# Opening modulation rows in pairs of groups, with 1024-column weight rows, and ten groups beside the first feed-forward

## What was changed

The opening makes eight groups as four pairs. A chunk is now one block of 128 rows by 1024 columns, so each row read from memory has 4 KB instead of 2 KB; a pair takes eight chunks. The first four chunks are issued right behind the loads of x and c, ahead of the barrier that ends the first block. The rows of a pair are evicted in one instruction and turned while the next pair is made. The squares of x, before in the first and the last group, come two to a pair. The opening is unrolled, without a loop. The first feed-forward takes ten groups instead of eleven: its first trip has none, and does its first three tiles together, block of h by block of h, as the other feed-forwards do that begin with a plain trip.

```diff
-    MOD_FIRST = GROUPS - FT // 2
+    MOD_FIRST = GROUPS - (FT // 2 - 1)
+    MOD_PAIRS = MOD_FIRST // 2
...
         if l == 0:
-            ffn1 = ([Gates('f1i0', n0, 0, MOD_FIRST, 0, 0)], [Gates('f1i1', n1, 0, MOD_FIRST + n0, 0, n0)])
+            ffn1 = ([Gates('f1i0', 1, 0), Gates('f1j0', n0 - 1, 2, MOD_FIRST, 0, 0, 'after plain')],
+                    [Gates('f1i1', n1, 0, MOD_FIRST + n0 - 1, 0, n0 - 1)])
...
+    def mod_weights(g, k):
+        return io['mod_w'][0:1, k * P:(k + 1) * P, g * 1024:(g + 1) * 1024].rearrange("a k n -> k (a n)")
...
             sp.dma_start(pages[:, 0:1], io['page_table'].rearrange("b (p a) -> (b p) a", a=1)).then_inc(rows_in, 16)
+            for k in range(4):
+                sp.dma_start(stage[:, k, :], mod_weights(0, k)).then_inc(stage_full[k], 16)
+            vectors(sp, 0)
...
                 if l == 0:
-                    mod_group(0)
-                    vectors(0, vrow0)
-                    with sp.Fori(1, MOD_FIRST) as g:
-                        mod_group(g)
+                    for g in range(MOD_PAIRS):
+                        for k in range(4 if g == 0 else 0, KD):
+                            load(chunk('mod', k, g, 8), mod_weights(g, k).unsqueeze(1))
...
+                def mod_pair(g):                                    # ScalarE
+                    for k in range(KD):
+                        split(chunk('mod', k + 2, g, 8))
+                        if g == 0 and k == 3:
+                            act.wait_ge(vec_turned, 1)
+                            nc.scalar.activation(vecT[:], PS[:, 3, 1, 0:124], ACT.Copy).then_inc(vec_ready, 1)
+                        if k % 4 == 1:
+                            square(xT[:, 2 * g + k // 4, :], 2 * g + k // 4)
+                    act.wait_ge(chunk_used, 8 * g + 8)
+                    if g:
+                        act.wait_ge(rows_turned, g)
+                    nc.scalar.activation(modrows[:], PS[0:2 * NC, 2 * (g % 2), :, :], ACT.Copy).then_inc(ev_a, 1)
...
+                def pair_turned(g):                                 # TensorE
+                    pe.wait_ge(ev_a, g + 1)
+                    if g >= 2:
+                        pe.wait_ge(ev_d, g - 1)
+                    for q in range(8):
+                        last = mm(PS[:, 1, g % 2, q * NC:(q + 1) * NC], modrows[:, q // 4, q % 4 * P:(q % 4 + 1) * P], sel18[:])
+                    last.then_inc(rows_turned, 1)
+
+                def mod_pair(g):
+                    for k in range(KD):
+                        ch = chunk('mod', k, g, 8)
+                        pe.wait_ge(lo_done, ch.number(1))
+                        if k == 0 and g >= 2:
+                            pe.wait_ge(ev_a, g - 1)
+                        for w in (w_hi, lows(ch)):
+                            for half in range(2):
+                                last = mm(PS[:, 2 * (g % 2), half, :], c_st[:, k, :], w[:, ch.slot, half * 512:(half + 1) * 512],
+                                          start=(k == 0 and w is w_hi), stop=(k == KD - 1 and w is not w_hi))
+                        last.then_inc(chunk_used, 1)
...
+                        if k == 2 and g:
+                            pair_turned(g - 1)
...
+                def mod_pair(g):                                    # VectorE
+                    for k in range(KD):
+                        split(chunk('mod', k + 2, g, 8))
+                        if k == 4 and g:
+                            pair_added(g - 1)
```

More of the change, by code:

```diff
@@ L93, in build @@
     GROUPS = 9 * DM // 512
-    MOD_FIRST = GROUPS - FT // 2
+    MOD_FIRST = GROUPS - (FT // 2 - 1)
+    MOD_PAIRS = MOD_FIRST // 2
+    assert MOD_FIRST == 2 * MOD_PAIRS
     class Gates:
@@ L106, in gate_phases @@
         n0, n1 = FH[0] // 2, FH[1] // 2
-        own, ahead = n0 + n1, n0 - 1 + n1
+        ahead = n0 - 1 + n1
         if l == 0:
-            ffn1 = ([Gates('f1i0', n0, 0, MOD_FIRST, 0, 0)], [Gates('f1i1', n1, 0, MOD_FIRST + n0, 0, n0)])
+            ffn1 = ([Gates('f1i0', 1, 0), Gates('f1j0', n0 - 1, 2, MOD_FIRST, 0, 0, 'after plain')],
+                    [Gates('f1i1', n1, 0, MOD_FIRST + n0 - 1, 0, n0 - 1)])
         else:
             left = GROUPS - ahead - (n0 - 1)
-            mods = own + (l - 1) * GROUPS + ahead
+            mods = ahead + (l - 1) * GROUPS + ahead
             ffn1 = ([Gates('f1i0', 1, 0), Gates('f1j0', n0 - 1, 2, ahead, l, mods, 'after plain')],
@@ L116, in gate_phases @@
         if l < L - 1:
-            mods = own + l * GROUPS
+            mods = ahead + l * GROUPS
             ffn2 = ([Gates('f2i0', 1, 0), Gates('f2j0', n0 - 1, 2, 0, l + 1, mods, 'after plain')],
@@ L124, in mods_added @@
     def mods_added(l):
-        return 1 + FT // 2 + l * GROUPS
+        return 1 + FT // 2 - 1 + l * GROUPS
     OUT_PAIRS = (1, 0, 2, 3)
@@ L139, in build @@
         for name, chunks, elems, ea, ed in (
-                [('mod', 4 * MOD_FIRST, BLK, MOD_FIRST, MOD_FIRST)] * (l == 0) +
+                [('mod', 8 * MOD_PAIRS, BLK, MOD_PAIRS, MOD_PAIRS)] * (l == 0) +
                 in_phases(segments[1][0]) + [('f1o0', 16, FH[0] // 2 * P, 8, 0)] +
@@ L271, in build @@
     cTf = over("cTf", [P, KD, NC], ffn0 + (TT + 3) * DM * 4)
-    vrow0 = over("vrow0", [P, P], ffn0)
-    vrow1 = over("vrow1", [P, P], arena0 + TOK * 4)
+    vrow = over("vrow", [P, P], arena0 + TOK * 4)
+    modrows = over("modrows", [2 * NC, 2, 512], arena0 + 2 * TOK * 4)
     yrow = over("yrow", [P, TT, DM], h_at)
@@ L444, in sem, with vectors @@
         return sems[name]
+    stage_full = [sem(f"stage_full{s}") for s in range(4)]
+    vec_in = sem("vec_in")
+    def mod_weights(g, k):
+        return io['mod_w'][0:1, k * P:(k + 1) * P, g * 1024:(g + 1) * 1024].rearrange("a k n -> k (a n)")
+    def vectors(sp, l):
+        for at, name, n in ((0, 'norm_pre', 24), (24, 'norm_post', 24), (48, 'mod_b', 72), (120, 'ssm_d', 4)):
+            v = io[name][bass.ds(l, 1)]
+            v = v.rearrange("a j (k p) -> (a j k) p", p=P) if len(v.shape) == 3 else v.rearrange("a (k p) -> (a k) p", p=P)
+            sp.dma_start(vrow[at:at + n, :], v).then_inc(vec_in, 16)
     with nc.Block() as block:
@@ L538, in _ @@
             own(nc.vector.tensor_scalar(pagef[:, 1:2], pagef[:, 0:1], 1.0, None, ALU.add))
-    stage_full = [sem(f"stage_full{s}") for s in range(4)]
     hi_done, lo_done, chunk_used = sem("hi_done"), sem("lo_done"), sem("chunk_used")
@@ L544, in build @@
     act_own, dve_own = sem("act_own"), sem("dve_own")
-    vec_in, vec_turned, vec_ready = sem("vec_in"), sem("vec_turned"), sem("vec_ready")
+    vec_turned, vec_ready = sem("vec_turned"), sem("vec_ready")
     rows_copied, rows_turned = sem("rows_copied"), sem("rows_turned")
@@ L706, in pair @@
                             sp.wait_ge(x_ready, (N + 2) * KD)
-                            vectors(l + 1, vrow1)
+                            vectors(sp, l + 1)
                     each(sp, s.trips, pair, last=False)
@@ L904, in scalar @@
                     split(chunk('mod', 1))
[L905 to L908, removed]
+                    for g in range(MOD_PAIRS):
+                        mod_pair(g)
                 def y_std(n):
@@ L955, in body @@
                             act.wait_ge(chunk_used, chunk(phase, 7, i, per).number(1))
-                            act.wait_ge(rows_turned, i + (MOD_FIRST + s.mods_before))
+                            act.wait_ge(rows_turned, i + (MOD_PAIRS + s.mods_before))
                             nc.scalar.activation(modrow[:], PS[0:2 * NC, 3, 0, :], ACT.Copy).then_inc(rows_copied, 1)
@@ L1318, in turn_rows @@
                     last.then_inc(rows_turned, 1)
[L1320 to L1323, removed]
+                def pair_turned(g):
[16 more added lines that the diff above has]
+                        last.then_inc(chunk_used, 1)
+                        if k == 2 and g == 0:
                             pe.wait_ge(vec_in, 64)
-                            nc.tensor.transpose(PS[:, 3, 1, 0:124], vrow0[0:124, :], ident[0:124, 0:124]).then_inc(vec_turned, 1)
-                    pe.wait_ge(ev_a, g + 1)
-                    turn_rows(0)
+                            nc.tensor.transpose(PS[:, 3, 1, 0:124], vrow[0:124, :], ident[0:124, 0:124]).then_inc(vec_turned, 1)
+                        if k == 2 and g:
+                            pair_turned(g - 1)
                 if l == 0:
[L1330 to L1334, removed]
+                    for g in range(MOD_PAIRS):
+                        mod_pair(g)
+                    pair_turned(MOD_PAIRS - 1)
                 token_tiles = [slice(t * P, (t + 1) * P) for t in range(TT)] + [slice(TOK - P, TOK)]
@@ L1468, in trip @@
                             pe.wait_ge(vec_in, 64 * (l + 2))
-                            nc.tensor.transpose(PS[:, 3, 1, 0:124], vrow1[0:124, :], ident[0:124, 0:124]).then_inc(vec_turned, 1)
+                            nc.tensor.transpose(PS[:, 3, 1, 0:124], vrow[0:124, :], ident[0:124, 0:124]).then_inc(vec_turned, 1)
```

(20 more changed lines are left out.)

## What the kernel has to compute

```python
mod = jax.nn.silu(c) @ mod_w + mod_b            # c: 9 rows of 1024; mod_w: 1024 x 9216 in each layer
sh0, sc0, gt0, sh1, sc1, gt1, sh2, sc2, gt2 = jnp.split(mod[:, None, :], 9, axis=-1)
h = modulate(rmsnorm(x, norm_pre[0]), sh0, sc0)
x = x + 0.5 * gt0 * rmsnorm(swiglu(h, ffn1_in, ffn1_out), norm_post[0])   # ffn1_in: 1024 x 5632
```

## The kernel as it stood

| | before |
|---|---|
| median of 3 runs | 3036.16 us (3030.32 to 3038.61) |
| the profiled execution's own time | 3037.65 us |
| its span in the trace | 3035.9 us |
| PE busy | 2889.0 us (95%) |
| DVE busy | 1691.7 us (56%) |
| ACT busy | 1194.6 us (39%) |
| POOL busy | 366.7 us (12%) |
| DMA, mean over the span | 107 GB/s |

### Profiler output for the unedited kernel

The page is one execution under the profiler, slowest core; times in us unless marked ns, Lnnn a source line. Parts: engine busy times, 40 slices in busy tenths (PEclk is TensorE's granted clock), DMA queues, the critical chain, the costliest instruction groups (busy, mean ns, idle before and its releaser), DMA issues.

```text
span 3035.9 us, 55826 instructions
## 1 busy us (share of the span) xinstructions
PE 2889.0 (95%) x21932; PEld 2699.1 (89%) x21932; DVE 1691.7 (56%) x3431; ACT 1194.6 (39%) x2027; POOL 366.7 (12%) x426
## 2 busy tenths in 40 slices
PE   6899999899999989999999999998999999999998
PEld 4899999899877689999999999998997767999997
DVE  4443346887869475424474424378878774632234
ACT  5532333545444244323334323245353532522222
POOL 2200000314115101000000000011240430100000
PEclk8999999899999999999999999989999999899999
DMA  7443443412223333434434434233222143332322
GB/s 241 136 150 102 135 152 97 132 50 63 57 76 111 114 108 119 149 101 144 131 92 132 137 101 151 86 103 104 56 60 65 62 132 114 89 97 75 106 72 67
DMA packets 452495, 324.21 MB, mean 107 GB/s; under 512 B 25113, under 2 KB 403345, under 8 KB 451546
## 3 DMA queue, kind: packets, MB, share of 16 engines
q1 hardware_dynamic: 446906, 296.60, 32.6%
q0 software_dynamic: 5408, 25.17, 2.5%
HBM read 310.48 MB, written 11.24 MB: 106 GB/s over the span
## 4 chain that ended last, share of the span: by engine, by line
PE 75%; DVE 16%; ACT 3%; issue 3%; DMA 2%; POOL 1%; SPq 0%; another core or an unknown queue 0%; ACTq 0%; DVEq 0%; POOLq 0%
PE PS L1303 75%; DVE lo_over L1942 1%; DVE score L2474 1%; DVE best L2473 1%; DMA stage<-in_mod_w 1%; DVE W L2404 1%; DMA stage<-in_w_branch_attn 1%; DVE score L2464 1%; DVE counting L2211 1%; PE PS L1511 1%; DVE xT L2031 1%; DVE E L2157 0%; DVE cand L2157 0%; DVE tmpn L2029 0%; DVE sm L2157 0%
## 5 line engine op out<-in xcount | busy, mean ns | idle before, releaser
L1303 PE MATMUL PS<-h_hi,w_hi 128*128 128x260 f32 (+1 forms) x4000 | 836.7, 291 | 32.3 <-POOL h_lo L2857 25.6
L1303 PE MATMUL PS<-h_lo,w_hi 128*128 128x260 f32 (+1 forms) x4000 | 812.8, 285 | 0.0
L1942 DVE TENSOR_TENSOR lo_apart<-stage,w_hi 128x1024 fp32r<-128x1024 f32 (+2 forms) x448 | 493.3, 1135 | 473.4 <-ACT w_hi L856 468.9
L1303 PEld LDWEIGHTS PS<-h_hi,w_hi 128*128 128x128 f32 (+1 forms) x4000 | 627.8, 191 | 81.8 <-issue 63.5
L1303 PEld LDWEIGHTS PS<-h_lo,w_hi 128*128 128x128 f32 (+1 forms) x4000 | 624.2, 191 | 0.0
L1303 PE MATMUL PS<-h_hi,lo_apart 128*128 128x260 f32 x2816 | 569.6, 284 | 0.0
L856 ACT ACTIVATE w_hi<-stage 128x1024 fp32r<-128x1024 f32 (+3 forms) x586 | 541.3, 954 | 51.1 <-DMA stage<-in_mod_w 17.4
L1303 PEld LDWEIGHTS PS<-h_hi,lo_apart 128*128 128x128 f32 x2816 | 437.3, 190 | 0.0
L1303 PE MATMUL PS<-hid_lo,w_hi 128*128 128x260 f32 x1408 | 284.3, 283 | 0.0
L1303 PE MATMUL PS<-hid_hi,w_hi 128*128 128x260 f32 x1408 | 283.9, 283 | 0.0
L1303 PE MATMUL PS<-hid_hi,lo_apart 128*128 128x260 f32 x1408 | 283.4, 283 | 0.0
(11 more groups left out here) (432 smaller groups left out, 4046.0 us busy)
## 6 DMA issues: line engine op xcount, KB each, us to landing
stage<-in_ffn_in SPq DMA_DIRECT2D x176, 512.0 KB
stage<-in_mod_w SPq DMA_DIRECT2D x144, 512.0 KB
stage<-in_w_in SPq DMA_DIRECT2D x72, 512.0 KB
stage<-in_ffn_out SPq DMA_DIRECT2D x64, 384.0 KB
stage<-in_ffn_out SPq DMA_DIRECT2D x64, 320.0 KB
stage<-in_w_out SPq DMA_DIRECT2D x16, 512.0 KB
x_hold<-xT SPq DMA_DIRECT2D x2, 2080.0 KB
xT<-x_hold SPq DMA_DIRECT2D x2, 2080.0 KB, 8.7
```

The source lines that it names most:

```text
L1303: return nc.tensor.matmul(out, lhsT, rhs, start=start, stop=stop)
L1942: nc.vector.tensor_tensor(lows(ch)[:, ch.slot, 0:ch.elems], stage[:, ch.slot, 0:ch.elems], w_hi[:, ch.slot, 0:ch.elems].bitcast(FP32), ALU ...
```

## Timing with the edit

The edit hardly moved the run time (-0.25%).

| | before | after |
|---|---|---|
| median of 20 runs each | 3035.83 us (3030.32 to 3041.79) | 3028.50 us (3020.00 to 3036.18) |
| ratio | | 0.9975, 95% interval 0.9967 to 0.9984 |
| span of the profiled execution | 3035.9 us | 3034.4 us |
| first matmul on h | 88.87 us | 93.48 us |
| end of the first half of the first feed-forward | 260.76 us | 257.54 us |

The kernel became 7.3 us faster by the medians. The profiled execution of the new kernel is the slowest of its 20 runs, so its whole span says little; its stretches say more. The windows answer to the earlier trace rows: the same stretches of the new kernel, with busy time of PE, PEld, DVE, ACT and POOL (instructions), granted clock, DMA share and GB/s.

The account below looks back on a forecast made before the run. The opening was taken to wait for weights and the feed-forward to be bound by TensorE. Gains of 4, 5 and 4.5 us summed to 13.5 us, giving 3022 us, range 3009 to 3033.

Parts of the forecast that it names:

- The opening: Weight-bound start of the kernel: early loads into idle DMA and spread squares outweigh one more group; 4 us gained.
- the seven loops: Buffer-slot rounds of four chunks in the opening: from about 24.4 us, at 7.3 us each, they end near 75.5.
- GpSimd's tail: End of the opening: GpSimd adds the last squares until 80.9 us; spreading squares over the pairs removes this wait.
- Rows of 4 KB: Weight loads in the opening: longer rows might shorten each loop by half a microsecond, ending it at 75.5 us.
- The three tiles: First feed-forward trip, made plain: three tiles per block of h let TensorE set the pace; 5 us gained.
- The group that left: TensorE-bound feed-forward: one group fewer saves its 16 double-width matmuls, some 4 us, and with the turning 4.5 us.
- The case against: Opening and feed-forward: loops stretch to 8.5 us, three-tile start gains nothing, plain trip waits for weights; 3040 us; slower 0.07.

## Review

### Why the prediction was right in direction and too large

The forecast was 3022 us (3009 to 3033), as a sum of 13.5 us: 4 for the opening, 5 for the three tiles, 4.5 for the group that leaves the feed-forward. 3028.5 us was measured, 7.3 us less than 3035.8 by the medians. Of the forecast's chances, a gain of 0.25% falls under "within 0.3%", which had 0.23, and not under "faster by over 0.3%", which had 0.70.

**The main cause of the outcome.** The first half of the first feed-forward (its input matmuls, from the first one on its input h) became 7.8 and 8.9 us shorter (171.9 us before, 164.1 and 163.0 us in two traces of the new kernel), because a group left it and its first three tiles are made together. The opening with its eighth group became 4.6 and 1.8 us longer (first matmul on h at 93.48 and 90.68 us, before 88.87), so the half ends 3.2 and 7.1 us earlier. By themselves the moved group and the plain first trip gain nothing that shows: with the old opening extended to eight groups, and the new feed-forward, the ratio was 0.9998 (0.9989 to 1.0007), its first matmul on h 8.3 us later than before and its first half 8.4 us shorter. The remade opening wins back 3.65 and 6.45 of these 8.3 us and so makes the difference, 0.9975 for 0.9998: the early loads bring the last chunk's split forward by 3.5 to 3.8 us (with them behind the barrier again the ratio was 0.9987), and a chunk takes some 1.80 instead of 1.91 us.

**The opening, the step that failed.** The forecast had the seven loops end near 75.5 us, "matmuls, eviction, turning and addition add about 3.5: 79 us", and took 4 us gained. The loops ended as forecast: the last low part was done at 75.85 us (74.63 + 1.22) and 75.52 us in the two traces. The tail was mis-sized, and with it the sign of the term: the addition ended at 84.40 and 81.61 us, 8.6 and 6.1 us after the loops, and the first matmul on h came 4.6 and 1.8 us later than before. Three things make up the 5.1 and 2.6 us beyond 3.5:

- The eviction (ScalarE's copy of the pair's rows) waits in ScalarE's order behind the splits of two feed-forward chunks, whose loads are still under way. It starts at 79.51 and 77.89 us, 2.4 and 1.1 us after the pair's last matmul.
- The turning takes 3.58 and 2.41 us, for 1.95 us at the high clock: 1.6 and 0.5 us.
- Without either, 1.25 us of matmuls, 1.0 us of eviction, 1.95 us of turning and 0.23 us of addition already make 4.4 us, 0.9 more than forecast. A pair needs 16 matmuls to be turned, where a group needed 8 (1.06 us).

The total behind them took another 1.0 us more at the low clock (2.26 and 2.27 us for 1.28). With the eviction put ahead of those splits it started 3.6 us after the last modulation chunk's split, for 6.0 and 4.7 us, but the ratio, 0.9977 (0.9967 to 0.9986), doesn't show that gain. The kernel before has the same order, but there the loads were done and the eviction, at 77.61 us, waited only for TensorE. The order stands in the diff, and the forecast didn't follow it.

**GpSimd's tail** did go, as forecast: its last addition starts at 75.20 us in the new kernel, and the chain no longer passes through its sums. But the eviction and turning ended as late, so its removal made the tail no shorter: from the last modulation chunk's split to the first matmul on h passed 16.3 us before, 17.1 us with the old opening and eight groups, 19.9 and 17.5 us in the new kernel.

**Rows of 4 KB.** The forecast allowed half a microsecond in each loop of four chunks if they landed sooner. With first splits at the same moment (the new kernel's first loads put back behind the barrier), the remade opening took 0.43 us less for four chunks than the old one (one trace each, and traces with the same loads lie 1.9 us apart over the 32 chunks); the rows have no run of their own.

**The three tiles.** Forecast 5 us, measured 2.8 to 3.9 us: with the tiles of the first trip made one after the other the half took 166.8 us. TensorE did set the pace, as forecast, but the mean of 0.13 us per matmul came from a stretch at the high clock (1.00 from 110 to 250 us). The start ran at the low one: two matmuls take 0.43 us until 98.8 us in the first trace, and 0.24 after. With TensorE kept busy by spare matmuls ahead of it the half took 161.5 us, 5.4 us less than with the tiles one after the other: at the high clock the term is about as large as forecast.

**The group that left.** Forecast 4.5 us, measured 5.05 us (171.89 us before, 166.84 us in that variant).

**The case against.** The forecast's counter-case named the low clock at the three-tile start, and there it was; but the start still gained 2.8 to 3.9 us and not nothing. Its 84 us for the opening leave out the tail: seven loops of 8.5 us from 24.4 us end at 83.9 us, and with 3.5 us behind them it is 87.4 us.

### What to carry to other kernels

Where an engine splits weights ahead of their use, look for the last eviction of a stage in its program order: behind a prefetch for the next stage it waits for that stage's loads. Moving work off the bound engine into an opening only pays if the opening grows by less than the bound engine saves, so price the two ends separately, from one event that both kernels have (here the first matmul on h). A mean taken in a warm stretch doesn't price the first matmuls behind an idle one.

### What the runs showed of the hardware

Between the opening and the feed-forward TensorE's clock fell in all eight traces (the kernel before, the new one twice, five variants): the granted clock is 0.50 from 84 to 90 us in six traces, and from 90 to 98 us in the other two. It rose again only some time into continuous work: in the new kernel's first trace it did back-to-back matmuls from 93.48 us at 0.43 us for two, until 98.82 us, in the second from 90.68 to about 93.9 us. TensorE in order of time, first trace of the new kernel:

```profile
98.38 0.64 PE L1306 MATMUL PS<-h_hi,lo_apart 128*128 128x260 f32 x2
...
98.82 0.56 PE L1306 MATMUL PS<-h_hi,w_hi 128*128 128x260 f32 x2
...
99.21 0.40 PE L1306 MATMUL PS<-h_lo,w_hi 128*128 128x260 f32 x2
...
99.45 0.40 PE L1306 MATMUL PS<-h_hi,lo_apart 128*128 128x260 f32 x2
```

The distance falls from 0.44 to 0.24 us, which is nearly half, and the granted clock goes from 0.50 to 1.00: these are the clock's two levels, 1.2 and 2.4 GHz. The Trainium skill, page "TensorE: Matmul & The Clock Gate", section "What's actually happening", says that the throttled state is the default and that activity releases it. By that rule a start behind idle time runs at half rate at first, and these traces agree: 0.43 us for two matmuls, then 0.24. With ten spare matmuls put right ahead of them, the first matmuls on h ran at 0.24 us for two from the start. Not every wait let the clock fall: with the first loads put back behind the barrier, the last turning (16 matmuls) came after a wait of 3.15 us and still took 1.95 us, at a granted clock of 0.98.

The clock can also fall near the start of a long busy stretch, which then takes one of two lengths. The same 1656 TensorE instructions of the chain, which the change doesn't touch, took 209.40 to 209.43 us seven times and 210.93 to 210.97 us nine times, in 16 occurrences in eight traces. The windows of one such stretch, in the kernel before and in the old opening with eight groups, show where the 1.5 us lie:

```profile
1306.00:1350.00 44.00, 44.00 (x368) 43.98 (x369) 9.25 (x11) 9.28 (x14) 0.00 (x0) 1.00 0.31 91
```

```profile
1306.00:1350.00 44.00, 44.00 (x357) 44.00 (x356) 8.57 (x10) 8.28 (x12) 0.00 (x0) 0.96 0.31 90
```

TensorE is busy all of the time in both, but at a mean clock of 0.96 in the second, which does 357 matmuls there for 368. All of the low clock lies in one piece: it is 0.50 from 1306.5 to 1309.5 us there, and 1.00 from 1310 us to the end of that window. The stretch began at 1304.23 us with a turning of 1.05 us, behind a wait of 1.01 us; in the kernel before the same wait and turning stand at 1305.16 us, and the clock stayed at 1.00. Such steps stand at other places of the program too: from 460 to 480 us the clock is 0.91 in four of the eight traces and 1.00 in the other four. So a comparison of whole spans by one trace each can't show a change of a few microseconds; the stretch where the change acts can.
